# The rotary key as rows of the narrow tile, and a latent projection of six tiles

## The chip, the cores and the metric

One Trainium2 chip; the kernel runs on one of its cores. The metric is the device time of one execution in microseconds (us). The engines of the core are TensorE (PE; the loading of its weights is shown apart as PEld), VectorE (DVE), ScalarE (ACT), GpSimd (POOL), and SyncE (SP), which issues the DMAs.

## What is computed

A block of attention, state space and sparse experts comes first and is not touched. Then come two layers of a hybrid block over 512 tokens of width 1024. A layer normalises its input and projects it to the inputs of three mixers (SSD, MLA, gated delta rule); the change concerns some of these projections and the MLA mixer. Cut to that:

```python
xn = rmsnorm(x, norm1_g)
proj = xn @ w_in
(ssd_z, ssd_xbc, ssd_dt, mla_cq, mla_ckv, mla_kr, gdn_qkv, gdn_z, gdn_b, gdn_a, gate_logits) = split(proj)
# mla_cq: 512 columns, mla_ckv: 256, mla_kr: 64; ssd_dt: 16, gdn_b: 8, gdn_a: 8
k_pe = apply_rope(mla_kr, cos, sin)         # shared by all eight heads
q_pe = apply_rope(q[..., 128:], cos, sin)   # 64 columns of each head
sc = q_nope @ k_nope + q_pe @ k_pe          # then scaled, masked, softmax, @ v
dt   = softplus(ssd_dt + bias);  beta = sigmoid(gdn_b)
g    = -exp(a_log) * softplus(gdn_a + bias) # then cumulative sums in chunks
```

`apply_rope` turns the two halves of 32 columns: `[t1 cos - t2 sin, t2 cos + t1 sin]`.

## The kernel before

Activations lie with features on the 128 partitions and the 512 tokens along the row. A weight tile is 128 output features by 1024 inputs. Every projection runs through `linears`, which takes a list of `Linear` (name, weights, number of tiles, steps after the product) and walks over all their tiles with one step number `i`. For each tile SP loads 512 KB into a ring of four, ACT makes the high part of the weights (L540, `weight_high`, three buffers), DVE the low part (L552, `weight_low`, two buffers), and PE makes 24 products of 512 columns (three for each of eight chunks of 128 inputs: high by high, low by high, high by low; L103 to L105). DVE then reads the bank and scales it by `rstd`. In step `i` DVE first makes the low part of tile `i + 2`, which needs the product of tile `i` to be done (two buffers), then evicts tile `i`, then does its share of any norm that runs beside. PE's tile `i + 2` waits for that low part.

A `GroupNorm` beside the projections does not follow the tiles' names but the step number: with `at = 7` and eight groups its group g is squared (ACT) in step 7 + g, summed by a product on PE and rooted on ACT in step 9 + g, and inverted and applied on DVE in step 10 + g:

```python
g, rest = divmod(i - n - self.at, self.pace)   # GroupNorm.at_step, n = 0, 2, 3
...
v.reciprocal(root, root).then_inc(self.inverse, 1)   # L319
```

Three stages of a layer matter here.

*gdn_in* (17 tiles). Tile 0 is the "narrow" tile: its 128 columns hold the 16 columns of dt in rows 0 to 15, the 8 of beta from row 32, the 8 of a from row 64, and zeros elsewhere. `NarrowRows` (from L2209) turns these rows into softplus, sigmoid and cumulative sums beside the other 16 tiles, on DVE in steps 2, 4, 5 and 11, on ACT in 3, 9, 10 and 12. It makes the chunks' sums by `tensor_tensor_scan` over rows 0 to 31 and 64 to 95, four chunks each (L2280), and splits the result into high and low rows (`cum_parts`), from which `spread_row` (L2294) later copies one row over 128 partitions by a product with 64 partitions.

*gdn_tail* (31 tiles): 8 gate tiles, 7 tiles "mla_in" (4 for the query latents, 2 for the key and value latents, and one that holds the 64 rotary key columns twice, evicted to `small`), 8 tiles "gdn_z", 8 tiles "gdn_out". Each gdn_z tile is scaled by DVE (L2098), goes through a Silu on ACT (L2102), is multiplied into the normalised output of the delta rule on DVE (L2105), and split into a high part on ACT (L2109) and a low part on DVE (L2110). The first gdn_out tile takes these eight results as its eight chunks, in order. The group norm above, over the delta rule's output, runs beside this stage.

*mla_swapped* (in `latent_attention`, from L2558). Queries' rotary parts (`rotated`, four tiles) and the key (`small`) are multiplied by a constant matrix that swaps halves (`swap`, a full-precision product, L2563); DVE multiplies the result by the sines (L2583), the original by the cosines (L2584) and adds (L2587). Then the key is split in two copies, one with its lower 64 rows zero (`odd_key`, in `spare`) and one with its upper rows zero (`small`), for odd and even heads. PE also transposes the values, 8 chunks of 4 pieces (L2568), which ACT copies out. The stage ends when all engines are done with it; then the attention begins.

## Time and profile before

| | |
|---|---|
| median of 3 timed runs | 5157.57 us (5157.56 to 5158.48) |
| the profiled execution | 5149.14 us, of which span 5147.2 us |
| PE busy | 96% of the span |
| DVE, ACT, POOL busy | 56%, 35%, 14% |
| mean granted clock of TensorE | 0.983 |

The span runs from the first to the last instruction. Busy shares are means over stages with different limits; which engine the others wait for is read from the rows of each stage. A row of the timeline gives the start and the duration in us, the engine, the line of the code, what is written and read, and in brackets how long the engine was idle before it and what ended that.

### The profile page before, as it was taken

How to read it: one execution, taken by the hardware profiler on the slowest of the kernel's cores; microseconds unless marked ns; L12 is line 12 of the kernel's file. 1: busy time of each engine (PE TensorE's matmuls, PEld its weight loads, DVE VectorE, ACT ScalarE, POOL GpSimd, SP SyncE). 2: the span in 40 equal slices, each digit the busy share in tenths (PEclk: the TensorE clock that was granted, in tenths of full speed). 3: DMA queues.
4: the chain of work that ended last, by engine and by line, in shares of the span. 5: the costliest groups of instructions: out<-in, count | busy, mean ns of one | idle time of the engine just before them, and what ended most of it. 6: DMA issues, size and time to landing. Idle time of an engine off the chain costs nothing. (4 is left out here: it accounts for less than half of the span.)

```text
span 5147.2 us, 62486 instructions
## 1 busy us (share of the span) xinstructions
PE 4939.9 (96%) x24184; PEld 4029.3 (78%) x24184; DVE 2903.8 (56%) x5300; ACT 1800.2 (35%) x2840; POOL 704.3 (14%) x494
## 2 busy tenths in 40 slices
PE   8979999999999999998999999999989999999999
PEld 6438688888887888877887777888878877777887
DVE  6676568888403544456546555553474466565533
ACT  3314433333322322233333334342333333343422
POOL 4641002233240000000300001000003100011000
PEclk9989999999999999998999999999999999999999
DMA  2012133555546555531022121322210221213222
GB/s 107 25 45 95 49 112 116 188 184 187 181 152 216 188 196 191 193 135 42 1 80 73 61 74 49 112 91 98 90 54 1 74 72 64 70 54 107 90 99 82
DMA packets 231733, 527.60 MB, mean 103 GB/s; under 512 B 19600, under 2 KB 89488, under 8 KB 230032
## 3 DMA queue, kind: packets, MB, share of 16 engines
q1 hardware_dynamic: 231440, 523.61, 29.9%
q8 instruction: 194, 3.18, 0.3%
q14 instruction: 99, 0.81, 0.1%
HBM read 448.03 MB, written 75.50 MB: 102 GB/s over the span
## 5 line engine op out<-in xcount | busy, mean ns | idle before, releaser
L552 DVE TENSOR_TENSOR weight_low<-ring,weight_high 128x1024 fp32r<-128x1024 f32 (+2 forms) x606 | 709.2, 1170 | 1230.0 <-PE banks L105 1164.8
L540 ACT CAST weight_high<-ring 128x1024 fp32r<-128x1024 f32 (+2 forms) x728 | 728.2, 1002 | 546.9 <-PE banks L105 518.9
L103 PE MATMUL banks<-x_high,weight_high 128*128 128x512 f32 x1856 | 758.7, 409 | 30.2 <-DVE weight_low L552 17.1
L552 POOL TENSOR_TENSOR weight_low<-ring,weight_high 128x1024 fp32r<-128x1024 f32 x122 | 301.0, 2468 | 3288.6 <-PE banks L105 2135.5
L105 PE MATMUL banks<-x_high,weight_low 128*128 128x512 f32 x1856 | 727.4, 392 | 0.0
L104 PE MATMUL banks<-x_low,weight_high 128*128 128x512 f32 x1856 | 727.0, 392 | 0.0
L103 PEld LDWEIGHTS banks<-x_high,weight_high 128*128 128x128 f32 x1856 | 351.3, 189 | 123.1 <-issue 26.8
L104 PEld LDWEIGHTS banks<-x_low,weight_high 128*128 128x128 f32 x1856 | 351.3, 189 | 82.0 <-issue 10.6
L103 PE MATMUL banks<-xn_high,weight_high 128*128 128x512 f32 x1024 | 410.5, 401 | 0.7 <-ACT hT L1744 0.7
L105 PEld LDWEIGHTS banks<-x_high,weight_low 128*128 128x128 f32 x1856 | 350.8, 189 | 74.6
L103 PE MATMUL banks<-act_high,weight_high 128*128 128x512 f32 x1024 | 399.0, 390 | 5.6 <-DVE act_low L1976 5.6
L105 PE MATMUL banks<-xn_high,weight_low 128*128 128x512 f32 x1024 | 399.3, 390 | 0.0
L105 PE MATMUL banks<-act_high,weight_low 128*128 128x512 f32 x1024 | 399.1, 390 | 0.0
L104 PE MATMUL banks<-act_low,weight_high 128*128 128x512 f32 x1024 | 399.0, 390 | 0.0
L104 PE MATMUL banks<-xn_low,weight_high 128*128 128x512 f32 x1024 | 398.9, 390 | 0.0
L1947 ACT CAST act_high<-activations 128x512 fp32r<-128x512 f32 x126 | 78.8, 625 | 489.1 <-PE banks L105 485.1
L103 PEld LDWEIGHTS banks<-act_high,weight_high 128*128 128x128 f32 x1024 | 192.6, 188 | 46.4 <-issue 6.4
L105 PEld LDWEIGHTS banks<-xn_high,weight_low 128*128 128x128 f32 x1024 | 192.2, 188 | 40.7
L105 PEld LDWEIGHTS banks<-act_high,weight_low 128*128 128x128 f32 x1024 | 192.6, 188 | 40.1
L104 PEld LDWEIGHTS banks<-act_low,weight_high 128*128 128x128 f32 x1024 | 192.5, 188 | 40.1
L103 PEld LDWEIGHTS banks<-xn_high,weight_high 128*128 128x128 f32 x1024 | 192.8, 188 | 36.3 <-ACT hT L1744 0.9
L1855 DVE TENSOR_SCALAR first_hot<-iota,spare,rstd 128x128 f32<-128x128 f32 x512 | 185.5, 362 | 63.0 <-ACT rstd L1769 47.2
(638 smaller groups left out, 9099.1 us busy)
## 6 DMA issues: line engine op xcount, KB each, us to landing
ring<-in_peer_u SPq DMA_DIRECT2D x128, 512.0 KB, 3.3
ring<-in_peer_v SPq DMA_DIRECT2D x128, 512.0 KB, 3.4
acts<-dot_act SPq DMA_DIRECT2D x128, 256.0 KB, 2.0
gates<-gate_block SPq DMA_DIRECT2D x64, 512.0 KB, 4.6
ring<-in_w_up SPq DMA_DIRECT2D x64, 512.0 KB, 3.2
ring<-in_w_down SPq DMA_DIRECT2D x64, 512.0 KB, 3.2
activations<-acts SPq DMA_DIRECT2D x126, 256.0 KB, 3.7
gates_in<-gates SPq DMA_DIRECT2D x126, 256.0 KB, 3.9
```

What stands on the lines that cost most here:

```text
L103: nc.tensor.matmul(out, w_high, x_high, start=start, stop=False)
L104: nc.tensor.matmul(out, w_high, x_low, start=False, stop=False)
L105: return nc.tensor.matmul(out, w_low, x_high, start=False, stop=stop)
L540: self.nc.scalar.copy(self.wH[:, g % HIGHS, 0:kc * P], self.ring[:, g % SLOTS, 0:kc * P]).then_inc(self.high_made, 1)
L552: ops.tensor_tensor(self.wL[:, g % LOWS, 0:kc * P], self.ring[:, g % SLOTS, 0:kc * P], self.wH[:, g % HIGHS, 0:kc * P].bitcast(F32), ALU.s ...
L1855: v.tensor_scalar(hotA[:, m % HOTS, k, :], iota, first[:, n:n + 1], gateT[:, n:n + 1], ALU.is_equal, ALU.mult)
L1947: nc.scalar.copy(aH[:, n % 2, :], weighed_tile(n)).then_inc(act_high, 1)
```

## The change

The rotary key's 64 columns go into rows 64 to 127 of the narrow tile, which were zeros and the rows of a; those of a move to row 16, beside dt. "mla_in" is left with six tiles. `NarrowRows` copies the raw key rows into `small` in step 2, where they stay until the MLA; the scans run over rows 0 to 31 alone, and the high and low rows of the sums follow. In mla_swapped PE makes the two copies of the key from the 64 rows: two half-size products with the identity into bank 4, two with the swap matrix into bank 5. Then come the transposes of chunk 7, whose home is `spare` (DVE writes its first result there), then the four swaps of the queries, and then the other transposes. DVE waits for the first transposes, multiplies bank 4 by the cosines and bank 5 by the sines, goes on with the queries as before, and makes the two zeroed copies at the end.

The diff, cut to its core:

```diff
-DT_ROWS, BETA_ROWS, A_ROWS = 0, 32, 64
+DT_ROWS, A_ROWS, BETA_ROWS, KR_ROWS = 0, 16, 32, 64
...
-    Linear("mla_in", dram["w_mla_in"], layer * 7, 7, DC, xn, [...
+    Linear("mla_in", dram["w_mla_in"], layer * 6, 6, DC, xn, [...
...  NarrowRows, ACT, step at + 10
-            a.copy(cum_parts[64:96, :], self.cum_high[64:96, :])
...  NarrowRows, DVE, step at
             dve.wait_ge(self.source.done[-1], 1)
+            v.tensor_copy(small[KR_ROWS:P, :], x[KR_ROWS:P, :])
             v.tensor_scalar(self.neg_abs, x, -1.0, None, ALU.mult).then_inc(self.dve_step, 1)
...  step at + 2
             v.tensor_copy(small[0:32, :], x[0:32, :])
-            v.tensor_copy(small[64:128, :], x[64:128, :])
...  step at + 3
-            for rows in (slice(0, 32), slice(64, 96)):
-                for t in range(TT):
+            rows = slice(0, 32)
+            for t in range(TT):
...  step at + 9
-            for r in (slice(0, 32), slice(64, 96)):
-                v.tensor_tensor(cum_parts[r.start + 32:r.stop + 32, :], cum[r, :], self.cum_high[r, :].bitcast(F32), ALU.subtract)
+            v.tensor_tensor(cum_parts[32:64, :], cum[0:32, :], self.cum_high[0:32, :].bitcast(F32), ALU.subtract)
...  latent_attention, PE
-                for n, x in enumerate(turning):
-                    if n >= 3:
-                        pe.wait_ge(rotated_one, n - 2)
-                    nc.tensor.matmul(banks[4 + n % 3], cst("swap"), x, start=True, stop=True).then_inc(swapped, 1)
+                for n, by in enumerate((ident, cst("swap"))):
+                    for half in (slice(0, 64), slice(64, P)):
+                        last = nc.tensor.matmul(banks[4 + n][half, :], by[KR_ROWS:P, KR_ROWS:P], raw_key, start=True, stop=True)
+                    last.then_inc(swapped, 1)
                 for n, c in enumerate(order):
...
                     last.then_inc(turned, 1)
+                    for f in range(4) if n == 0 else ():
+                        if f >= 1:
+                            pe.wait_ge(rotated_one, f)
+                        nc.tensor.matmul(banks[4 + (f + 2) % 3], cst("swap"), rotated[:, f, :], start=True, stop=True).then_inc(swapped, 1)
...  latent_attention, DVE
+                dve.wait_ge(turned, 1)
+                dve.wait_ge(swapped, 1)
+                nc.vector.tensor_tensor(odd_key, banks[4], cosT, ALU.mult).then_inc(rotated_one, 1)
+                dve.wait_ge(swapped, 2)
+                nc.vector.tensor_tensor(key_sines, banks[5], sinT, ALU.mult).then_inc(rotated_one, 1)
...
-                dve.wait_ge(turned, 1)
-                nc.vector.memset(odd_key[0:64, :], 0.0)
-                link(nc.vector.tensor_tensor(odd_key[second, :], x[second, :], first_sines[second, :], ALU.add))
-                nc.vector.tensor_tensor(x[0:64, :], x[0:64, :], first_sines[0:64, :], ALU.add)
-                nc.vector.memset(x[second, :], 0.0)
+                link(nc.vector.tensor_tensor(small[first, :], odd_key[first, :], key_sines[first, :], ALU.add))
+                nc.vector.memset(small[second, :], 0.0)
+                nc.vector.memset(odd_key[first, :], 0.0)
+                nc.vector.tensor_tensor(odd_key[second, :], odd_key[second, :], key_sines[second, :], ALU.add)
...  delta_rule
-    spread_row(nc, banks[b], row_parts[1], A_ROWS, h, pick).then_inc(spread, 1)
+    spread_row(nc, banks[b], row_parts[1], 0, A_ROWS + h, pick).then_inc(spread, 1)
...  the weights' layout
+        w[:, KR_ROWS:P] = part(l, 5)
-        return _tiles(np.concatenate([part(l, 3), part(l, 4), kr, kr], axis=1))
+        return _tiles(np.concatenate([part(l, 3), part(l, 4)], axis=1))
```

How it moves instructions shows at three places. First DVE in gdn_tail of layer 0, where the latent tiles (`mla_c`, `small`) end and the gdn_z tiles begin (`mixed` is the norm's scratch, `hT` its result). Before:

```order
L319 RECIPROCAL mixed<-mixed 128x512
L322 SCALAR_TENSOR_TENSOR hT<-gdn_v,vec,mixed 128x512
L552 TENSOR_TENSOR weight_low<-ring,weight_high 128x1024
L2151 TENSOR_TENSOR small<-banks,rstd 128x512
L319 RECIPROCAL mixed<-mixed 128x512
L322 SCALAR_TENSOR_TENSOR hT<-gdn_v,vec,mixed 128x512
L552 TENSOR_TENSOR weight_low<-ring,weight_high 128x1024
L2098 TENSOR_TENSOR mixed<-banks,rstd 128x512
```

Now, at the same reciprocals:

```order
L319 RECIPROCAL mixed<-mixed 128x512
L322 SCALAR_TENSOR_TENSOR hT<-gdn_v,vec,mixed 128x512
L552 TENSOR_TENSOR weight_low<-ring,weight_high 128x1024
L2151 TENSOR_TENSOR mla_c<-banks,rstd 128x512
L319 RECIPROCAL mixed<-mixed 128x512
L322 SCALAR_TENSOR_TENSOR hT<-gdn_v,vec,mixed 128x512
L552 TENSOR_TENSOR weight_low<-ring,weight_high 128x1024
L2098 TENSOR_TENSOR mixed<-banks,rstd 128x512
L2105 TENSOR_TENSOR hT<-hT,mixed 128x512
L2110 TENSOR_TENSOR gdn_y_low<-hT,gdn_y_high 128x512
L319 RECIPROCAL mixed<-mixed 128x512
```

The step of `small` is gone, and the reciprocal that stood behind it stands behind the first gdn_z tile: four of the eight now lie among gdn_z tiles, where three did.

Second, PE in mla_swapped of layer 0. Before:

```order
L527 MATMUL banks<-ones 128x128 x9
L60 UNCONDITIONAL_BRANCH
L2558 UNCONDITIONAL_BRANCH
L2563 MATMUL banks<-small,consts_sb 128x512
L2563 MATMUL banks<-mla_rotated,consts_sb 128x512 x4
L2568 MATMUL banks<-ident,spare 128x128 x4
L2568 MATMUL banks<-ident,scratch 128x128 x28
```

Now:

```order
L527 MATMUL banks<-ones 128x128 x9
L60 UNCONDITIONAL_BRANCH
L2556 UNCONDITIONAL_BRANCH
L2560 MATMUL banks<-small,ident 64x512 x2
L2560 MATMUL banks<-small,consts_sb 64x512 x2
L2566 MATMUL banks<-ident,spare 128x128 x4
L2571 MATMUL banks<-mla_rotated,consts_sb 128x512 x4
L2566 MATMUL banks<-ident,scratch 128x128 x28
```

One product for the key became four of half size, and the transposes of chunk 7 (`spare`) moved ahead of the queries' products.

Third, DVE at the start of the same stage. Before:

```order
L2577 UNCONDITIONAL_BRANCH
L2583 TENSOR_TENSOR mla_probs<-banks,sinT 128x512
L2584 TENSOR_TENSOR small<-small,cosT 128x512
L2583 TENSOR_TENSOR mla_probs<-banks,sinT 128x512
L2584 TENSOR_TENSOR mla_rotated<-mla_rotated,cosT 128x512
L2587 TENSOR_TENSOR mla_rotated<-mla_rotated,mla_probs 128x512
```

Now:

```order
L2579 UNCONDITIONAL_BRANCH
L2585 TENSOR_TENSOR spare<-banks,cosT 128x512
L2587 TENSOR_TENSOR mla_probs<-banks,sinT 128x512
L2591 TENSOR_TENSOR mla_probs<-banks,sinT 128x512
L2592 TENSOR_TENSOR mla_rotated<-mla_rotated,cosT 128x512
L2594 TENSOR_TENSOR mla_rotated<-mla_rotated,mla_probs 128x512
```

DVE's first instruction now writes `spare` from bank 4, behind the transposes that read `spare`; the number of instructions up to the end of the stage is the same.

## Rows read from the trace of the kernel before

**Rows 1.** The page, part 1: busy us, share of the span, instructions.

```profile
PE 4939.9 (96%) x24184; PEld 4029.3 (78%) x24184; DVE 2903.8 (56%) x5300; ACT 1800.2 (35%) x2840; POOL 704.3 (14%) x494
```

**Rows 2.** Timeline, DVE, gdn_tail, gate and latent tiles: start us, duration us, instruction, [idle].

```profile
2662.86 1.23 DVE L552 TENSOR_TENSOR weight_low<-ring,weight_high 128x1024 fp32r<-128x1024 f32 x1 [3.61 <-PE banks L105]
...
2668.30 1.22 DVE L552 TENSOR_TENSOR weight_low<-ring,weight_high 128x1024 fp32r<-128x1024 f32 x1 [3.61 <-PE banks L105]
...
2705.44 1.23 DVE L552 TENSOR_TENSOR weight_low<-ring,weight_high 128x1024 fp32r<-128x1024 f32 x1 [0.46 <-PE banks L105]
...
2711.78 1.23 DVE L552 TENSOR_TENSOR weight_low<-ring,weight_high 128x1024 fp32r<-128x1024 f32 x1 [0.47 <-PE banks L105]
```

**Rows 3.** Timeline, DVE, gdn_tail, gdn_z tiles of layer 0.

```profile
2716.30 3.35 DVE L319 RECIPROCAL mixed<-mixed 128x512 f32<-128x512 f32 x1
...
2737.46 1.22 DVE L552 TENSOR_TENSOR weight_low<-ring,weight_high 128x1024 fp32r<-128x1024 f32 x1
...
2756.93 1.23 DVE L552 TENSOR_TENSOR weight_low<-ring,weight_high 128x1024 fp32r<-128x1024 f32 x1 [0.26 <-ACT weight_high L540]
...
2760.83 0.69 DVE L2110 TENSOR_TENSOR gdn_y_low<-hT,gdn_y_high 128x512 fp32r<-128x512 f32 x1 [0.68 <-ACT gdn_y_high L2109]
```

**Rows 4.** Timeline, PE, gdn_tail, after gdn_z begins.

```profile
2738.73 0.50 PE L103 MATMUL banks<-x_high,weight_high 128*128 128x512 f32 x1 [2.82 <-DVE weight_low L552]
...
2761.58 0.50 PE L103 MATMUL banks<-gdn_y_high,weight_high 128*128 128x512 f32 x1 [1.47 <-DVE gdn_y_low L2110]
```

**Rows 5.** Timeline, PE, gdn_in of layer 0.

```profile
2320.33 0.50 PE L103 MATMUL banks<-x_high,weight_high 128*128 128x512 f32 x1 [1.01 <-DVE weight_low L552]
...
2327.72 0.50 PE L103 MATMUL banks<-x_high,weight_high 128*128 128x512 f32 x1 [1.65 <-DVE weight_low L552]
```

**Rows 6.** Timeline, DVE, gdn_in of layer 0.

```profile
2312.31 1.23 DVE L552 TENSOR_TENSOR weight_low<-ring,weight_high 128x1024 fp32r<-128x1024 f32 x1 [1.34 <-ACT weight_high L540]
...
2318.09 0.42 DVE L2273 COPY small<-scratch 64x512 f32<-64x512 f32 x1
...
2319.05 1.23 DVE L552 TENSOR_TENSOR weight_low<-ring,weight_high 128x1024 fp32r<-128x1024 f32 x1
...
2323.68 2.73 DVE L2280 TENSOR_TENSOR_SCAN cum<-ones,scratch 32x128 f32<-32x128 f32 x8
2326.43 1.23 DVE L552 TENSOR_TENSOR weight_low<-ring,weight_high 128x1024 fp32r<-128x1024 f32 x1
```

**Rows 7.** Timeline, all engines, mla_swapped of layer 0.

```profile
2865.84 1.10 PE L2563 MATMUL banks<-small,consts_sb 128*128 128x512 f32 x2 [1.41 <-PEq L60]
2866.34 0.19 PEld L2563 LDWEIGHTS banks<-mla_rotated,consts_sb 128*128 128x128 f32 x1 [0.24 <-issue]
...
2866.77 0.19 PEld L2563 LDWEIGHTS banks<-mla_rotated,consts_sb 128*128 128x128 f32 x1 [0.24 <-issue]
2866.97 0.69 DVE L2583 TENSOR_TENSOR mla_probs<-banks,sinT 128x512 f32<-128x512 f32 x1 [3.39 <-PE banks L2563]
...
2869.04 0.49 PEld L2563 LDWEIGHTS banks<-mla_rotated,consts_sb 128*128 128x128 f32 x2 [0.36 <-DVE mla_probs L2583]
...
2870.84 4.01 ACT L2575 COPY mla_v<-banks 128x512 f32<-128x512 f32 x8 [7.78 <-PE banks L2568]
...
2878.68 0.48 DVE L2594 MEMSET small<- 64x512 f32 x1
...
2879.47 0.77 PE L1021 MATMUL banks<-mla_c,gdn_v 128*128 128x128 f32 x2 [5.61 <-PEq L60]
```

**Rows 8.** Waits, us 2711 to 2763: who waited for whom, us, times, longest.

```profile
ACT mixed L2102 <- DVE mixed L2098: 22.3, 8, 5.6
```

**Rows 9.** Timeline, PE, first attention stage.

```profile
208.47 1.12 PE L1021 MATMUL banks<-qkT 64*128 64x512 f32 x2
```

**Rows 10.** Timeline, PE, first stage of the delta rule, layer 0.

```profile
2407.82 0.79 PE L2297 MATMUL banks<-small_parts,row_pick 64*128 64x512 f32 x1
2407.82 0.79 PE L2297 MATMUL banks<-cum_parts,row_pick 64*128 64x512 f32 x1
```

More of the change, by code:

```diff
@@ L2143, in latents @@
                         def latents(f):
-                            return c6[:, f, :] if f < 6 else small[:]
+                            return c6[:, f, :]
                         with ExitStack() as tail:
@@ L2150, in second_block @@
                             linears(nc, "gdn_tail", [
-                                gate, Linear("mla_in", dram["w_mla_in"], layer * 7, 7, DC, xn, [("dve", True, lambda f, ps, s: nc.vector.tensor_tensor(latents(f), ps, rstd, ALU.mult))]),
+                                gate, Linear("mla_in", dram["w_mla_in"], layer * 6, 6, DC, xn, [("dve", True, lambda f, ps, s: nc.vector.tensor_tensor(latents(f), ps, rstd, ALU.mult))]),
                                 Linear("gdn_z", dram["w_gdn_z"], layer * 8, 8, DC, xn,
@@ L2154, in second_block @@
                                 out], weights, banks, ahead=Ahead(weights, dram["w_mla_uq"], layer * 12, 4), norms=[norm])
-                        latent_attention(nc, dram, layer, qT, latents, yT, xn, col, cst, ones, weights, rstd, banks, ident, scratch, tools, spare,
+                        latent_attention(nc, dram, layer, qT, latents, small, yT, xn, col, cst, ones, weights, rstd, banks, ident, scratch, tools, spare,
                                          cosT[:], sinT[:])
@@ L2276, in dve_at @@
         if i == self.at + 3:
-            for rows in (slice(0, 32), slice(64, 96)):
-                for t in range(TT):
-                    s = slice(t * P, (t + 1) * P)
-                    last = v.tensor_tensor_scan(cum[rows, s], ones[rows, :], e[rows, s], 0.0, ALU.mult, ALU.add)
+            rows = slice(0, 32)
+            for t in range(TT):
+                s = slice(t * P, (t + 1) * P)
+                last = v.tensor_tensor_scan(cum[rows, s], ones[rows, :], e[rows, s], 0.0, ALU.mult, ALU.add)
             last.then_inc(self.rows_ready, 1)
@@ L2516, in _, with latent_attention @@
                     nc.gpsimd.tensor_tensor(CE[:, h % 4, :], CE[:, h % 4, :], xp[:, 10 + h // 8, 0:T], ALU.mult).then_inc(c_scaled, 1)
-def latent_attention(nc, dram, layer, qT, latents, yT, xn, col, cst, ones, weights, rstd, banks, ident, scratch, tools, spare, cosT, sinT):
+def latent_attention(nc, dram, layer, qT, latents, small, yT, xn, col, cst, ones, weights, rstd, banks, ident, scratch, tools, spare, cosT, sinT):
     with ExitStack() as held:
@@ L2550, in latent_attention @@
         pr = sb("mla_probs", [P, 3, T])
-        first_sines, odd_key = pr[:, 2, :], spare[:, 1, :]
+        key_sines, odd_key = pr[:, 2, :], spare[:, 1, :]
         with stage(nc, "mla_swapped mla_turned mla_copied mla_rotated dve_step split_step") as (
                 block, swapped, turned, copied, rotated_one, dve_step, split_step):
-            turning = [latents(6)] + [rotated[:, f, :] for f in range(4)]
+            raw_key = small[KR_ROWS:P, :]
             order = (7, *range(7))
@@ L2579, in _ @@
                 link = Chain(dve, dve_step)
-                for n, x in enumerate(turning):
+                first, second = slice(0, 64), slice(64, P)
+                dve.wait_ge(turned, 1)
[3 more added lines that the diff above has]
+                nc.vector.tensor_tensor(key_sines, banks[5], sinT, ALU.mult).then_inc(rotated_one, 1)
+                for f in range(4):
+                    x, n = rotated[:, f, :], f + 2
@@ L2581, in _ @@
                     dve.wait_ge(swapped, n + 1)
[L2582 to L2583 removed]
+                    nc.vector.tensor_tensor(pr[:, f % 2, :], banks[4 + n % 3], sinT, ALU.mult).then_inc(rotated_one, 1)
                     link(nc.vector.tensor_tensor(x, x, cosT, ALU.mult))
                     dve.wait_ge(rotated_one, n + 1)
[L2586 to L2587 removed]
+                    link(nc.vector.tensor_tensor(x, x, pr[:, f % 2, :], ALU.add))
@@ L2588, in _ @@
                 link = Chain(dve, split_step)
-                x, second = latents(6), slice(64, P)
-                dve.wait_ge(turned, 1)
-                nc.vector.memset(odd_key[0:64, :], 0.0)
-                link(nc.vector.tensor_tensor(odd_key[second, :], x[second, :], first_sines[second, :], ALU.add))
-                nc.vector.tensor_tensor(x[0:64, :], x[0:64, :], first_sines[0:64, :], ALU.add)
-                nc.vector.memset(x[second, :], 0.0)
+                link(nc.vector.tensor_tensor(small[first, :], odd_key[first, :], key_sines[first, :], ALU.add))
@@ L3057, in mla_in @@
     def mla_in(l):
-        kr = part(l, 5)
-        return _tiles(np.concatenate([part(l, 3), part(l, 4), kr, kr], axis=1))
+        return _tiles(np.concatenate([part(l, 3), part(l, 4)], axis=1))
     d["w_mla_in"] = both(mla_in)
```

6 lines of the change are left out of this document (1 added, 5 removed).

## Prediction

> **What bounds the kernel now.** Read the page first: TensorE (PE) is busy for 4939.9 of 5147.2 us [rows 1], so a removed weight tile ought to come off the end. That is true only where PE never waits, so the next view is the timeline of the stages that the change touches, once for VectorE (DVE) and once for PE. Each layer has three of them. The two layers read alike, to a few hundredths of a us per step, so I work out layer 0 and double it.
>
> In the narrow-tile stage ("gdn_in") the reader is to see PE starting late after idle, released by DVE's low weight part [rows 5]: there DVE is behind, and it stays busy without a gap [rows 6]. In the stage that loses a tile ("gdn_tail") there are three stretches. The gate tiles go at PE's pace, 5.44 us a step (2662.86 to 2668.30 [rows 2]). The latent tiles go at 6.34 us (2705.44 to 2711.78 [rows 2]), since PE runs a product of the group norm behind each, and DVE still has 0.47 us of idle per step. In the gdn_z tiles DVE takes over: a step that holds the norm's reciprocal of 3.35 us lasts 8.56 us (three of them, 2711.78 to 2737.46 [rows 2, 3]), one without it 4.87 us (four, 2737.46 to 2756.93 [rows 3]). PE waits for DVE there, 2.82 us at one point, and 1.47 us for the last gdn_y_low at the end [rows 4]. In the stage that rotates the key ("mla_swapped") DVE is the last engine: it works from 2866.97 to 2879.16 (2878.68 plus 0.48), and PE resumes at 2879.47 after 5.61 us of idle [rows 7].
>
> **The change part by part, for one layer.**
>
> *The narrow tile's rows.* The rotary key rides in columns 64 to 127 of a tile that was multiplied whole anyway, so PE pays nothing. On DVE the 64-row copy of 0.42 us moves from step i = 4 to step i = 2, and four of eight scans go: they took 2.73 us together, so 1.37 us. The next low part but one (2319.05) comes 0.43 us sooner, since the copy no longer stands ahead of it. PE, which waited 1.01 us for it, starts at 2319.90 in place of 2320.33. The low part after that (2326.43) comes 0.43 + 1.37 = 1.80 us sooner and is done by about 2325.9; PE has by then finished its tile at 2327.72 - 1.65 - 0.43 = 2325.6 and still waits a little. So PE starts 1.80 us sooner [rows 5, 6], and no later tile of the stage waits: the whole rest moves by 1.80 us. The copy at its new place is hidden by the 1.34 us for which DVE waits at 2312.31 [rows 6]; if that cover went, it would cost its 0.43 us. Bounds: both waits gone, -2.7; nothing won and the copy paid, +0.4. I take **-1.8**, because both waits name DVE. A third subtraction on DVE and a 32-row cast on ScalarE (ACT) also go; both run while PE is the bound, and are worth nothing.
>
> *The seventh latent tile.* Gone are 24 products, one load, one high and one low part and one eviction: 5.44 us of PE. But the norm's eight reciprocals are tied to the step number, not to the tile, so the fourth last of them moves from a latent tile into a gdn_z tile. The gdn_z work on DVE begins one step sooner, at 2705.44 (no backlog: DVE was idle just before [rows 2]). It then lasts four steps of 8.56, three of 4.87, and the last 4.59 us to the end of gdn_y_low (2756.93 to 2761.52 [rows 3]): 53.4 us, so it ends at 2758.9 against 2761.5. The out projection's last chunk waits for exactly this [rows 4], and the eight out tiles behind it are unchanged. So **-2.6** and not -5.4: the other 2.8 us come back as PE idle. By PE alone the bound is -5.44; from the other side it is 0, if DVE's steps grew by as much as their earlier start saves. ACT gets two more table loads in these steps, which its idle covers: it waits 22.3 us for DVE over the eight gdn_z tiles [rows 8].
>
> *The rotation.* Before, the first product of 512 columns starts at 2865.84 and DVE's first instruction follows at 2866.97. Now DVE's first instruction also waits for chunk 7's four transposes, which stand behind four half-size key products. A full-precision product is two passes of 0.43 us (2866.34 to 2866.77), so 0.86 us. From the start of the last product's weights to the first thing that the transposes release (ACT's copy) it is 2870.84 - 2869.04 = 1.80 us. DVE therefore begins at 2865.8 + 3 x 0.86 + 1.8 = 2870.2, which is 3.2 us later [rows 7]. Its chain keeps 18 instructions of the same sizes, with one wait on itself less, so some 0.2 us shorter. PE's four query products run behind the transposes and are done before DVE asks; the 28 other transposes start by about 2873.5, and ACT's copies, 4.01 us for eight [rows 7], end by about 2877.6, well ahead of DVE's new end at 2882.2. So **+3.0**. What is queued behind DVE's wait is its whole chain, and PE, ACT and the attention behind it wait for that. No row shows a product of 64 x 64. A row with 64 partitions and 512 columns takes 1.12 us for its two passes [rows 9] and the 128-partition one 1.10 [rows 7], so halving the contraction saves nothing; at 1.12 each the term is +4.0. If the two halves of a pair ran beside each other completely, 1.7 us would go, and it is +1.3. I take 0.86 each, the row nearest in place.
>
> Where two neighbouring products use different halves of the partitions, the trace shows them starting together (both at 2407.82 [rows 10]). The Trainium skill (TensorEngine Tiling (Array Packing), Key Properties) says that tiles of a divided array run independently, and this pair agrees; but it also says that changing the tiling mode drains TensorE, which speaks against this change, and no run here shows that price. By the first rule the rotation costs +1.7 in place of +3.0. The key's two halves share their partitions and differ in columns, which no row here shows. The same rule takes something away: small_parts and cum_parts now share partitions, so that pair goes one after the other. This costs some 0.4 us per pair on PE, beside DVE work that is the bound there, so nothing.
>
> **Sum.** -1.8 - 2.6 + 3.0 = -1.4 us a layer, -2.8 us in all. Against the profiled execution, 5149.14 us (span 5147.2 and 1.9 around it), that is 5146.3. The timed runs lie 8.4 us above that execution (median 5157.57), so the predicted median is 5154.8.
>
> **Rivals.**
> *The halves run side by side.* In place of eight passes in a row, each pair's second half overlaps its neighbour's: five times 0.43 in place of eight, 1.3 us a layer. For it: the pair that starts together [rows 10]; against it: the common partitions. 2 x (-2.7) = -5.4: 5152.2.
> *The whole tile comes off.* If DVE hid the moved reciprocal, gdn_tail would give 5.44, and with the cheaper rotation 2 x (-1.8 - 5.4 + 1.7) = -11: 5146.6. Against it: DVE has no idle of 3 us in any gdn_z step with a reciprocal, and PE waits for it there [rows 4].
> *The half-size products are dear.* Place: the four key products ahead of DVE's chain, with nothing beside them. From 1.2 us a product (0.86 + 1.4 / 4) the change is slower than before. At twice 0.86 it is +3.4 more a layer, +4.1 in all: 5161.7. For it: a new array shape between two others; against it: the 1.12 us of a 64-partition product [rows 9].
> That the change isn't made as said is no case: the order shows one tile fewer and the moved reciprocal.
>
> **How the numbers follow.** The forecast gets 0.53, the side-by-side halves 0.25, the whole tile 0.09, the dear products 0.13. Adding the terms' ends gives 2 x (-2.7 - 5.4 + 1.3) = -14 to 2 x (0.4 + 0 + 4.0) = +9, so 5144 to 5166; for 8 in 10 I leave out the whole tile and the worse part of the dear products: 5148 to 5160. About 0.2% (10.3 us) can be told from no change: faster than 5147.3 is the whole tile's case, 0.09; slower than 5167.9 needs products at some 2.5 us each, 0.04; the rest, 0.87, is no change that can be told.
>
> **What would show it.** PE's second and third wait for a low part in gdn_in fall from 1.01 and 1.65 to about 0.6 and 0.3 us. Four gdn_z steps of 8.56 us in place of three, with PE idle about 2.6 and 2.8 us ahead of two of them, and the stage 2.6 us shorter. DVE's first instruction of mla_swapped some 4.4 us after PE's first product in place of 1.1, and PE's resumption 3 us later. The forecast is wrong if the gdn_z steps with a reciprocal get shorter than 8 us, or if the key products take less than 0.6 or more than 1.2 us each.

## The result and the profile after

The changed kernel takes 5148.45 us (median of 20 runs, 5137.56 to 5154.62) against 5154.77 us (median of 20, 5148.84 to 5166.62), 6.3 us less by the medians. The ratio over all these runs is 0.9983, 95% interval 0.9976 to 0.9989: 8.8 us less, between 5.7 and 12.4. The forecast was 2.8 us less, which lies outside. Its range for the time, 5148 to 5160, just holds the median of 5148.45.

The page of the profiled execution of after says almost nothing of this. Span and PE's row (busy us, share, instructions):

```profile
span 5148.6 us, 62390 instructions
...
PE 4940.1 (96%) x24148; PEld 4025.4 (78%) x24148; DVE 2899.2 (56%) x5286; ACT 1802.4 (35%) x2840; POOL 705.6 (14%) x494
```

PE is as busy as before [rows 1], although two weight tiles of 5.44 us have gone. The mean granted clock was 0.981 against 0.983, and PE at a lower clock is busy for longer (0.85 us in place of 0.43 for a pass of 512 columns in one of the experiments). One profile against one profile is no measure here; the stages must be read one by one.

**gdn_in.** VectorE's timeline (start, duration, instruction, [idle]) with the moved 64-row copy, then three low parts of weights; below it PE's two late starts (the timeline lists waits from 0.15 us on):

```profile
2304.93 0.42 DVE L2261 COPY small<-scratch 64x512 f32<-64x512 f32 x1
...
2312.46 1.22 DVE L552 TENSOR_TENSOR weight_low<-ring,weight_high 128x1024 fp32r<-128x1024 f32 x1 [0.79 <-ACT weight_high L540]
...
2318.66 1.22 DVE L552 TENSOR_TENSOR weight_low<-ring,weight_high 128x1024 fp32r<-128x1024 f32 x1
...
2324.57 1.19 DVE L552 TENSOR_TENSOR weight_low<-ring,weight_high 128x1024 fp32r<-128x1024 f32 x1
```

```profile
2308.25 0.50 PE L103 MATMUL banks<-x_high,weight_high 128*128 128x512 f32 x1 [0.47 <-DVE weight_low L552]
...
2319.94 0.50 PE L103 MATMUL banks<-x_high,weight_high 128*128 128x512 f32 x1 [0.47 <-DVE weight_low L552]
```

From the low part that waits for ACT's high part (2312.31 [rows 6], now 2312.46) to the low part behind the scans it was 14.12 us and is 12.11: 2.01 us less. PE waits 0.47 us in place of 1.01, and less than 0.15 in place of 1.65 [rows 5].

The copy of 0.42 us at its new place is not hidden altogether. It stands ahead of a low part for which PE now waits 0.47 us (2308.25). For the next low part VectorE waits for ACT in both kernels (0.79 us in place of 1.34), so PE, late by the copy, no longer has the wait of 0.27 us that it had there before:

```profile
2313.59 0.50 PE L103 MATMUL banks<-x_high,weight_high 128*128 128x512 f32 x1 [0.27 <-DVE weight_low L552]
```

Some 0.2 us of the new wait remain as a loss. What the whole edit gives shows at the end of the stage. From VectorE's eviction ahead of the copy (2301.33, before 2301.17) to the start of PE's last product of the stage, the 18 layers of the nine profiles of the two kernels (the others stand further below) have three lengths, by the mean granted clock of this stretch:

| granted clock | before, us | changed, us |
|---|---|---|
| 0.96 | 94.0 (3 layers) | 91.9 (3 layers) |
| 0.95 | 95.6 (2) | 93.5 (7) |
| 0.93 | 97.2 (3) | none; 95.1 with the norm at step 3 |

At the same clock the changed kernel is 2.1 us shorter each time.

**gdn_tail.** VectorE's timeline from the first gdn_z eviction, with the first and the last of the four reciprocals that now fall among them; then PE's three waits; then PE in two stretches (us, PE busy, granted clock, DMA share, GB/s):

```profile
2700.54 0.68 DVE L2098 TENSOR_TENSOR mixed<-banks,rstd 128x512 f32<-128x512 f32 x1
...
2703.91 3.35 DVE L319 RECIPROCAL mixed<-mixed 128x512 f32<-128x512 f32 x1
...
2729.57 3.34 DVE L319 RECIPROCAL mixed<-mixed 128x512 f32<-128x512 f32 x1
...
2749.37 0.68 DVE L2098 TENSOR_TENSOR mixed<-banks,rstd 128x512 f32<-128x512 f32 x1
```

```profile
2726.34 0.50 PE L103 MATMUL banks<-x_high,weight_high 128*128 128x512 f32 x1 [2.59 <-DVE weight_low L552]
...
2734.89 0.50 PE L103 MATMUL banks<-x_high,weight_high 128*128 128x512 f32 x1 [1.19 <-DVE weight_low L552]
...
2752.87 0.50 PE L103 MATMUL banks<-gdn_y_high,weight_high 128*128 128x512 f32 x1 [2.01 <-DVE gdn_y_low L2110]
```

```profile
2725.00:2729.00 4.00, 2.66 (x9) 0.84 0.37 130
2729.00:2733.00 4.00, 4.00 (x15) 0.74 0.00 1
```

From the first to the last gdn_z eviction it is 2749.37 - 2700.54 = 48.83 us, which is four steps of 8.56 and three of 4.87 (before: 45.15, three and four [rows 2, 3]). From the first gate eviction to the last out eviction the stage takes 172.11 us against 174.76: 2.65 us less. That PE waits only 1.19 us the second time is no gain: the clock had fallen to 0.84 and 0.74 in between, so PE itself was slower. A fall of the clock behind one of the two waits of 2.6 and 2.8 us stands in all ten layers of the changed kernel's five profiles, and in none of the eight of before (mean granted clock over the gdn_z tiles 0.97 against 1.00 in the first profiles). It costs this stage nothing, since VectorE is the last: the stage takes 172.10 to 172.14 us in all ten, 174.75 to 174.80 in the eight.

**mla_swapped.** All engines; the form "64*64 64x512" is a product of 64 by 64 with 512 columns:

```profile
2857.01 1.08 PE L2560 MATMUL banks<-small,ident 64*64 64x512 f32 x4 [1.35 <-PEq L60]
2857.47 0.17 PEld L2560 LDWEIGHTS banks<-small,consts_sb 64*64 64x64 f32 x2 [0.26 <-issue]
2857.89 1.05 PE L2560 MATMUL banks<-small,consts_sb 64*64 64x512 f32 x4
2857.90 0.17 PEld L2560 LDWEIGHTS banks<-small,consts_sb 64*64 64x64 f32 x2 [0.26 <-issue]
...
2858.88 0.66 PE L2566 MATMUL banks<-ident,spare 128*128 128x128 f32 x4
...
2859.57 0.69 DVE L2585 TENSOR_TENSOR spare<-banks,cosT 128x512 f32<-128x512 f32 x1 [4.76 <-PE banks L2566]
...
2871.93 0.77 PE L1021 MATMUL banks<-mla_c,gdn_v 128*128 128x128 f32 x2 [5.71 <-PEq L60]
```

The four key products, two passes each, start in four slots some 0.43 us apart, two passes in a slot: 1.87 us from 2857.01 to the transposes at 2858.88. VectorE starts 2.56 us after the first product (before 1.13) and PE resumes 14.92 us after it (before 2879.47 - 2865.84 = 13.63 [rows 7]). So the stage is 1.29 us longer, not 3.0.

Together 2 x (2.0 + 2.65 - 1.29) = 6.7 us less (6.9 with the 2.1 of gdn_in's end), inside the measured interval.

### The profile page after: what moved, and what is told of

The parts are those of the page before. It is cut to its first block and busy times, and to the rows that moved or that the text cites. A ratio compares the mean times of both kernels' runs of the same rounds, so it can differ in the third digit from the quotient of the medians.

```text
span 5148.6 us, 62390 instructions
## 1 busy us (share of the span) xinstructions
PE 4940.1 (96%) x24148; PEld 4025.4 (78%) x24148; DVE 2899.2 (56%) x5286; ACT 1802.4 (35%) x2840; POOL 705.6 (14%) x494
## 5 line engine op out<-in xcount | busy, mean ns | idle before, releaser
L103 PE MATMUL banks<-x_high,weight_high 128*128 128x512 f32 x1840 | 753.9, 410 | 29.2 <-DVE weight_low L552 15.8
L104 PEld LDWEIGHTS banks<-xn_low,weight_high 128*128 128x128 f32 x1024 | 192.8, 188 | 35.5
```

The lines of the kernel that those rows point to most:

```text
L103: nc.tensor.matmul(out, w_high, x_high, start=start, stop=False)
L104: nc.tensor.matmul(out, w_high, x_low, start=False, stop=False)
```

## The experiments

### The order of the key products

```diff
-for n, by in enumerate((ident, cst("swap"))):
-    for half in (slice(0, 64), slice(64, P)):
+for half in (slice(0, 64), slice(64, P)):
+    for n, by in enumerate((ident, cst("swap"))):
```

> The four half-size key products in another order: both of the lower half (by the identity, by the swap matrix), then both of the upper half. Nothing else is changed against the changed kernel. Theory (two neighbouring half-size products that read the same partitions and fill different column halves run side by side, 0.88 us a pair): now only the second and the third product are neighbours in different halves, so the four take three times 0.88 = 2.6 us in place of 1.8; VectorE's first instruction of the stage comes 2.56 + 0.88 = 3.4 us after TensorE's first product, and the end of its chain 0.9 us later against the stage's start than in the changed kernel, in each layer. Rival (the products go one after the other whatever the order, and the forecast was too high for another reason, such as a shorter way through the transposes): the order makes no difference, and VectorE still starts 2.56 us after the first product.

The timeline of this kernel, all engines, and one stretch of 0.3 us (us, busy and instructions of PE, PEld, DVE, ACT, POOL, clock, DMA share, GB/s):

```profile
2861.09 1.08 PE L2560 MATMUL banks<-small,ident 64*64 64x512 f32 x4 [1.33 <-PEq L60]
...
2861.98 1.06 PE L2560 MATMUL banks<-small,consts_sb 64*64 64x512 f32 x4
...
2863.66 0.69 DVE L2586 TENSOR_TENSOR spare<-banks,cosT 128x512 f32<-128x512 f32 x1 [4.74 <-PE banks L2567]
...
2876.02 0.77 PE L1021 MATMUL banks<-mla_c,gdn_v 128*128 128x128 f32 x2 [5.71 <-PEq L60]
```

```profile
2861.20:2861.50 0.30, 0.30 (x2) 0.09 (x3) 0.00 (x0) 0.00 (x0) 0.00 (x0) 1.00 0.00 0
```

VectorE starts 2.57 us after PE, not 3.4, and the stage takes 14.93 us: the order makes no difference, as the rival said. But its reason is wrong too, for two products are under way at once (x2 in a stretch shorter than a pass). The trace names both pairs of ident passes ahead of the swap passes, although the program has a swap product between them. Either the upper half's product overtook the one ahead of it, or the instructions reached TensorE in another order than the program's; the trace has the starts alone and can't tell these apart. The Trainium skill (TensorE: Matmul & The Clock Gate, Part 3: Packing small matmuls — row/col tiling) says that products start and end strictly in program order. If TensorE got them in the program's order, this run differs from that, and the measurement decides. That the pairs run side by side fits another sentence of the Trainium skill (TensorEngine Tiling (Array Packing), Key Properties), that different tiles of the array can load weights and multiply in parallel.

### All four products in one half

```diff
-for half in (slice(0, 64), slice(64, P)):
+for half in (slice(0, 64), slice(0, 64)):
```

> The changed kernel with all four half-size key products sent to the lower half of the banks' rows: the lower halves are computed twice and the upper halves are left out, so this part of the rotary key is not made. The order of the key products did not matter in the run before this one: with the products of the two halves no longer neighbours, TensorE still took 1.8 us for the four and VectorE started 2.57 us after the first. Theory (products that fill different column halves run side by side, neighbours or not; those that fill the same half go one after the other): now no two can overlap, the four take 4 x 0.88 = 3.5 us, and VectorE's first instruction comes 2.56 + 1.76 = 4.3 us after TensorE's first product; the stage is 14.92 + 1.76 = 16.7 us long. Rival (a product of 64 x 64 takes half the time of one of 128 x 128, whatever runs beside it): 1.8 us for the four, VectorE after 2.6 us, the stage 14.9 us as in the changed kernel.

Layer 1, all engines, then stretches as above, of layer 1 and of layer 0:

```profile
4287.58 1.90 PE L2560 MATMUL banks<-small,ident 64*64 64x512 f32 x4 [1.34 <-PEq L60]
4288.03 0.13 PEld L2560 LDWEIGHTS banks<-small,ident 64*64 64x64 f32 x1 [0.29 <-issue]
...
4289.32 1.88 PE L2560 MATMUL banks<-small,consts_sb 64*64 64x512 f32 x4
...
4291.82 0.69 DVE L2585 TENSOR_TENSOR spare<-banks,cosT 128x512 f32<-128x512 f32 x1 [6.43 <-PE banks L2566]
```

```profile
4287.65:4287.95 0.30, 0.30 (x1) 0.09 (x2) 0.00 (x0) 0.00 (x0) 0.00 (x0) 1.00 0.00 0
2858.00:2861.00 3.00, 2.88 (x4) 0.95 (x5) 0.00 (x0) 0.00 (x0) 0.00 (x0) 0.52 0.00 0
```

One pass at a time, eight slots of 0.43 us, also where the bank changes between ident and swap, and VectorE starts 4.24 us after the first product; the stage takes 16.61 us. In layer 0 the clock was at the lower level (0.52), each pass took 0.85 us and the stage 21.00. The rival falls: a half-size pass takes as long as a whole one, and the gain comes from the other half of the columns alone. The 4.24 us are the 4.4 that the prediction had for the changed kernel.

### The query first

```diff
+nc.tensor.matmul(banks[4], cst("swap"), rotated[:, 0, :], start=True, stop=True).then_inc(swapped, 1)
 for n, by in enumerate((ident, cst("swap"))):
     for half in (slice(0, 64), slice(64, P)):
-        last = nc.tensor.matmul(banks[4 + n][half, :], ...)
+        last = nc.tensor.matmul(banks[5 + n][half, :], ...)
...
 # VectorE: sines, cosines and sum of query tile 0, then the key's two products, then tiles 1 to 3
```

> The changed kernel with the product of the first query tile ahead of the key's four, and VectorE's three instructions for that tile ahead of the key's two; sums and sizes are the same. Theory (all that the rotation lost is that VectorE's chain begins 1.4 us later; its length is the same 12.1 us): VectorE starts some 1.1 us after TensorE's first product as it did before, the key's products and chunk 7's transposes are done within the first tile's 2.4 us, and the stage is 1.4 us shorter than in the changed kernel, in each layer: 2.8 us less in all, about 0.9995 of the changed kernel, ratio to before about 0.9977 to 0.9983. Rival (part of the loss comes from the extra waits inside VectorE's chain, or ScalarE's copies and the transposes set the end): the chain starts sooner but ends the same, and the stage keeps its length.

```profile
2860.67 1.10 PE L2558 MATMUL banks<-mla_rotated,consts_sb 128*128 128x512 f32 x2 [2.23 <-PEq L60]
...
2861.80 0.69 DVE L2586 TENSOR_TENSOR mla_probs<-banks,sinT 128x512 f32<-128x512 f32 x1 [4.20 <-PE banks L2558]
...
2864.31 0.69 DVE L2593 TENSOR_TENSOR spare<-banks,cosT 128x512 f32<-128x512 f32 x1 [0.49 <-PE banks L2567]
...
2874.62 0.76 PE L1021 MATMUL banks<-mla_c,gdn_v 128*128 128x128 f32 x2 [4.53 <-PEq L60]
```

VectorE starts 1.13 us after PE again, then waits 0.49 us for chunk 7's transposes, which stand behind the key's products. The stage takes 13.95 us: 0.97 of the 1.29 us come back. So the rotation's loss is VectorE's later start. Time: 5144.70 us, ratio 0.9983 (0.9974 to 0.9992); 1.9 us can't be seen there.

### The old work on the narrow tile's rows

```diff
-v.tensor_copy(small[KR_ROWS:P, :], x[KR_ROWS:P, :])     # step at
+v.tensor_copy(small[KR_ROWS:P, :], x[KR_ROWS:P, :])     # step at + 2
-rows = slice(0, 32)
+for rows in (slice(64, 96), slice(0, 32)):
```

> The changed kernel with the narrow tile's work on VectorE as it was in gdn_in: the 64-row copy stands again in step 4 and not in step 2, and four scans of 32 rows (whose results nobody reads) are made again ahead of the other four. Theory (the narrow tile's edit gives 2.1 us a layer, through the copy of 0.42 us and four scans of 0.34 us each ahead of two low weight parts): PE's waits ahead of gdn_in's third and fourth low part come back to 1.0 and 1.65 us, tile 8 starts 2.1 us later, and the time is 4.2 us above the changed kernel: ratio to before about 0.9991. Rival (the idle of PE in gdn_in is absorbed later, or the moved copy costs at its new place what it saves at the old): no later start of the stages behind gdn_in, 0.9983.

In its later place the copy takes rows that VectorE has already overwritten with a softplus, so the key is not the raw one. VectorE's timeline, then PE's waits:

```profile
2315.93 1.23 DVE L552 TENSOR_TENSOR weight_low<-ring,weight_high 128x1024 fp32r<-128x1024 f32 x1 [1.34 <-ACT weight_high L540]
...
2330.07 1.19 DVE L552 TENSOR_TENSOR weight_low<-ring,weight_high 128x1024 fp32r<-128x1024 f32 x1
```

```profile
2323.95 0.50 PE L103 MATMUL banks<-x_high,weight_high 128*128 128x512 f32 x1 [1.01 <-DVE weight_low L552]
...
2331.31 0.50 PE L103 MATMUL banks<-x_high,weight_high 128*128 128x512 f32 x1 [1.63 <-DVE weight_low L552]
```

The two waits are back to a hundredth or two of a us, and the stretch is 14.14 us again. To the end of gdn_in, read as above, it is 97.2 us at a granted clock of 0.93 and 95.5 at 0.95, the lengths of the kernel before. So the edit is worth 2.0 to 2.1 us a layer, and the rival, by which nothing of it reaches the end of the stage, falls. The time, 5157.44 us, ratio 1.0002 (0.9993 to 1.0012), is higher than the 0.9991 expected. The end of gdn_in stood at a lower clock in this profile (0.71 over 20 us, where the first profile of after has 0.82); whether the timed runs had that more often than those of the changed kernel isn't shown.

### The group norm four steps earlier

```diff
-... chunks_of(mixT), banks, 7)
+... chunks_of(mixT), banks, 3)
```

> The changed kernel with the group norm of gdn_tail started at step 3 in place of 7: its eight reciprocals fall in steps 6 to 13, two gate tiles and the six latent tiles, and none in a gdn_z step. Theory (the second half of the removed tile's 5.44 us was given back because one more reciprocal of 3.35 us fell in a gdn_z step that VectorE bounds): the first gdn_z eviction comes 4 x 0.90 = 3.6 us later, the seven steps between the gdn_z evictions go at TensorE's 5.44 us in place of 51.6 - 2.8 = 48.8 us in all, so 38.1, and the out tiles begin without the wait of 2.0 us; the stage is about 7.4 us shorter than in the changed kernel, 14.9 us over both layers: ratio to before about 0.9983 - 0.0029 = 0.9954. Rival (ScalarE, which then changes its tables between Sigmoid and Sqrt in gate steps, or VectorE's backlog in them, becomes the bound): gate steps with a reciprocal take up to 8.5 us in place of 6.34, two or three of them, and of the 7.4 us 1 to 5 remain.

> The kernel before (seven latent tiles) with the group norm at step 3 in place of 7. It tells how much of the time the tile itself is worth. Theory: the reciprocals leave the three dear gdn_z steps; 3 x 8.56 + 4 x 4.87 = 45.2 us become 7 x 5.44 = 38.1, the first eviction comes 3 x 0.90 = 2.7 us later, and the wait of 1.47 us ahead of the out tiles goes beside it; about 4.5 us a layer, 9 in all: ratio to before about 0.9983. The difference to the changed kernel with the same step is then 2 x (5.44 + 2.1 - 1.4) = 12 us. Rival (the whole tile can't come off even then): the two kernels with step 3 lie 6 us apart like the two with step 7, or the gate steps get longer by as much as the gdn_z steps get shorter, and the ratio is 1.000.

> The changed kernel with the group norm at step 3, a second time. Theory: ratio to before again 0.9952 within 0.0013, and about 0.9964 of the changed kernel that is timed beside it (2 x 8.0 us in gdn_tail, 117.8 + 2.7 in place of 128.6); gdn_tail's 117.8 us stand in both layers. Rival (the clock falls in the rotation stage, 15.86 us in place of 14.92 in both layers of its first profile, belong to this kernel): 15.8 us there again in both layers.

VectorE's timeline of the changed kernel with step 3: the first and the last reciprocal, the first and the last gdn_z eviction:

```profile
2656.71 3.34 DVE L319 RECIPROCAL mixed<-mixed 128x512 f32<-128x512 f32 x1
...
2701.08 3.34 DVE L319 RECIPROCAL mixed<-mixed 128x512 f32<-128x512 f32 x1
...
2706.26 0.68 DVE L2098 TENSOR_TENSOR mixed<-banks,rstd 128x512 f32<-128x512 f32 x1
...
2744.00 0.68 DVE L2098 TENSOR_TENSOR mixed<-banks,rstd 128x512 f32<-128x512 f32 x1
```

| first gate eviction to last out eviction, us | norm at step 7 | at step 3 | ratio to before at step 3 |
|---|---|---|---|
| before, seven latent tiles | 174.76 | 169.52 | 0.9973 (0.9963 to 0.9984) |
| changed, six | 172.11 | 164.05 | 0.9952 (0.9938 to 0.9965), again 0.9957 (0.9943 to 0.9971) |
| what the tile is worth | 2.65 | 5.47 | |

All eight reciprocals are done before the first gdn_z eviction, and the eight evictions lie 37.74 us apart in place of 48.83. PE has no wait left in the stage, so the whole tile of 5.44 us comes off. This shows what the prediction had argued: the missing half of the tile was one reciprocal that had moved into steps in which VectorE is the last. The gain of 8.06 us a layer over the changed kernel was 0.7 more than expected, and the kernel before gained 5.25 where 4.5 was expected. The rival with the ScalarE bound falls: gate steps with a reciprocal take 6.34 us. So does the one by which the whole tile can't come off, by the stage's length; the two ratios, 0.9952 and 0.9973, are too uncertain to tell 6 us from 12. In one thing the last expectation's rival holds: the rotation stage took 15.8 to 16.0 us in all four layers of the two profiles in place of 14.92, with the clock at 0.50 to 0.52 over the 3.1 us from the first of chunk 7's transposes on. So 2 us of the gain go there. The second timing gave 0.9973 of the changed kernel beside it (0.9957 over 0.9984), where 0.9964 was expected.

### Step 3 and the query first, transposes ahead of the key

> The kernel with the group norm started at step 3, and in the rotation stage this order on TensorE: first query tile, the four transposes of chunk 7, the key's four products, the other query tiles; VectorE does the first query tile ahead of the key. Theory: the stage of the rotation lost 1.29 us by the later start of VectorE's chain (13.63 to 14.92 us); with the query first it was 13.95 with a wait of 0.49 us for chunk 7's transposes, and with these ahead of the key's products that wait goes, so 13.5 us. Against the kernel with step 3 alone, whose stage was 15.86 because the granted clock fell to 0.54 in it, that is 1.4 to 2.4 us a layer, 2.8 to 4.7 in all, on 5127.0: about 5123, ratio to before 0.9942 to 0.9947. Rival (the shorter stage only moves the wait: TensorE's first product there comes later by as much, since ScalarE's high weight parts for the gate tiles end last in the stage before): 0.9952 as with step 3 alone.

> The kernel with the group norm at step 3 and the first query tile ahead of the key, a second time, beside the one with step 3 alone. Theory (its rotation stage is 13.61 against 14.92 us, and the 5 us by which it was slower in the first timing came from falls of the clock in the SSD stage, 4.2 us in each layer of its profile): 2.6 us less than the kernel with step 3 alone, ratio to before about 0.9947. Rival (the shorter stage brings more falls of the clock behind it): 0.9958 again, and the long SSD head of 42.1 us again in both layers.

```profile
2850.31 1.10 PE L2558 MATMUL banks<-mla_rotated,consts_sb 128*128 128x512 f32 x2 [1.24 <-PEq L60]
...
2853.50 0.69 DVE L2593 TENSOR_TENSOR spare<-banks,cosT 128x512 f32<-128x512 f32 x1
...
2863.92 0.77 PE L1021 MATMUL banks<-mla_c,gdn_v 128*128 128x128 f32 x2 [4.38 <-PEq L60]
```

No wait is left in VectorE's chain, and the stage takes 13.61 us in all four layers, as short as before the change. TensorE's first product comes no later, so the first expectation's rival falls. The time doesn't follow: 5131.94 us where 5123 was expected, ratio 0.9958 (0.9944 to 0.9971), and again 5131.82, 0.9961 (0.9947 to 0.9975), beside 5127.00 and 5134.89 of the kernel with step 3 alone. The head of the SSD stage (SSD is the first of the three mixers; its head is the time from VectorE's first to its last write of the masked `ssd_L`) took 42.1 us in three of its four layers and 40.5 in the fourth, in place of 37.9, as the second expectation's rival had it. That a shorter rotation stage brings this isn't shown: the kernel before, with 13.63 us, had a long head in one of eight layers, and with the norm at step 3, with 13.62 us, in none of two. The times of the two orders with step 3 can't be told apart; both beat the changed kernel.

### More profiles of the two kernels as they are

> The changed kernel once more, unchanged, for a second profile. Theory (in the first profile the granted clock fell to 0.50 at the head of the SSD stage in both layers, 4.2 us each, which the profile of before doesn't have; this differs from execution to execution and is not the change): the fall is missing in at least one layer, or stands elsewhere, and with the terms read so far (2.1 + 2.4 - 1.29 = 3.2 us a layer) the span is 5138 to 5145 us where it is missing in both. Rival (the change brings it, since SSD's spread rows come from another place): 4.2 us longer again in both layers, span 5147 to 5150.

> The kernel before, unchanged, for a second profile. Theory (the head of the SSD stage has two lengths, 37.9 and 42.1 us from its first to its last mask, by the granted clock, and both come in any kernel; so far the short one stood in 4 of 4 layers with the old rotation and in 8 of 16 with the new one): the stages that don't depend on the clock repeat to 0.1 us (gdn_tail 131.3 us from the first latent eviction to the last out eviction, the rotation stage 13.63), and the long SSD head may come in either layer. Rival (only the changed kernel has the long head): 37.9 us in both layers again.

> The changed kernel once more, timed against before on this chip, with a third profile. Theory (2.0 us in gdn_in, 2.65 in gdn_tail, minus 1.29 in the rotation: 3.4 us a layer, 6.8 in all, and nothing more): ratio 0.9987, and the interval, some 0.001 wide to each side, holds it. Rival (the change also makes the falls of the clock rarer or more frequent, by some 4 us in all): 0.9979 or 0.9995 at the centre. In the profile gdn_tail's 128.6 us and the rotation's 14.92 us stand again in both layers.

> The kernel before, unchanged, for a third profile. Theory (falls of the clock come in every kernel and are no step of the change): of the stretches that take two lengths, the SSD head (37.9 or 42.1 us) and the end of gdn_in, at least one differs from the two profiles so far in some layer. Rival (the change itself decides them): gdn_in's beginning to gdn_tail's beginning takes 199.7 and 195.3 us in the two layers again, and the SSD head 37.9 in both.

> The changed kernel, unchanged, for a fourth profile. Theory: the SSD head takes 37.9 or 42.1 us by no rule that the change sets (two profiles had it long in both layers, one short in both). Rival (the change makes it long, and the third profile was the exception): 42.1 us in both layers.

> The kernel before, unchanged, for a fourth profile. Theory and rival as for the third: with a long SSD head in any of its layers the rival that only the changed kernel has one falls; with 37.9 us in all eight layers it gains.

> The changed kernel, unchanged, for a fifth profile. Theory and rival as for the fourth; over the five profiles of each kernel the mean difference of the stretch from gdn_in to the end of the SSD head shows whether falls of the clock add to the 6.8 us of the three steps or take from it.

Ten us of the SSD stage in layer 0, from 2 us ahead of VectorE's first mask, of before, after and the third profile of after (columns as above):

```profile
3170.28:3180.28 10.00, 9.62 (x56) 6.49 (x55) 4.59 (x7) 8.43 (x26) 5.83 (x5) 1.00 0.01 2
```

```profile
3163.54:3173.54 10.00, 10.00 (x32) 6.63 (x32) 2.52 (x4) 6.73 (x21) 4.40 (x4) 0.55 0.01 2
```

```profile
3163.71:3173.71 10.00, 9.62 (x56) 6.50 (x55) 4.59 (x7) 8.42 (x26) 5.83 (x5) 1.00 0.01 2
```

The instructions are the same; at a clock of 0.55 PE gets 32 of them begun where it is 56 otherwise, and the head takes 42.1 us. From VectorE's second step on the narrow tile (L2624, now L2629) to the span's end (the 2296 to 2303 us ahead of it are not touched):

| | us in each profile | mean | SSD head long |
|---|---|---|---|
| before | 2851.0, 2851.1, 2848.7, 2857.9 | 2852.2 | 1 of 8 layers |
| changed | 2852.3, 2855.5, 2839.0, 2845.1, 2838.8 | 2846.2 | 4 of 10 layers |

The three touched stretches repeat to 0.1 us (the rotation in one layer excepted, where the clock fell in it). Where another stretch differs by more than 1 us from profile to profile, the granted clock in it differs too, as at the end of gdn_in. The second profile of the changed kernel, with a span of 5155.9 us, had the long head in both layers again, as its rival said; the third to fifth had none. That only the changed kernel has a long head is refuted by the fourth profile of before; that it has one more often can't be told from so few. The means differ by 6.0 us. The second timing of the changed kernel gave 0.9984 (0.9975 to 0.9993), so 3.6 to 12.9 us, which holds the sum of 6.7 as well.

## Why the prediction was right or wrong

- *gdn_in*, -1.8: right in the main, 0.2 to 0.3 us too small. The copy and the scans took 0.54 and 1.47 us out of the two steps, a little more than their own durations of 0.42 and 1.37. One reading missed: the copy at its new place was put down as hidden by VectorE's idle time of 1.34 us, but it delays the low part ahead of that idle time, and PE waits 0.47 us for it. It came out nearly free because PE's next wait of 0.27 us went.
- *gdn_tail*, -2.6: measured -2.65, with the four steps of 8.56 us as worked out, and the experiment with step 3 confirms that the rest was given back to VectorE.
- *The rotation*, +3.0: this is the step that failed. The four key products were put down as serial, "3 x 0.86", since they share their partitions. They run in pairs, because the halves fill different columns (all four in one half took 3.5 us), and cost 1.87 us. The measured 1.29 us is the lower end that the prediction had named for halves that overlap completely (VectorE 1.43 us later, its chain 0.14 shorter). The rival with the halves side by side, given 0.25, named what happened; its term was 1.7, as it let the two pairs cost five passes and not four. The nearest row in place was of products that fill all columns, and so could not tell.
- *What would make it wrong*: the bound named there, key products below 0.6 us each, was crossed: 1.87 / 4 = 0.47.
- *The switch between products of 64 by 64 and of 128 by 128*, for which the prediction had no price: in after the first transpose starts 0.52 us behind the start of the last key pass (2858.36 to 2858.88), where pass follows pass at 0.43. Some 0.1 us, and it is in the 1.29.
- *small_parts and cum_parts*, put down as serial and free. PE's timeline of after, first stage of the delta rule:

```profile
2406.03 0.79 PE L2295 MATMUL banks<-small_parts,row_pick 64*128 64x512 f32 x1
2406.63 0.49 PE L2295 MATMUL banks<-cum_parts,row_pick 64*128 64x512 f32 x1
```

  They started together before [rows 10]; now the second begins 0.60 us later, at the lower clock (0.33 at the full one, 2409.03 to 2409.36). The stage isn't longer: from the first of these rows to the first gate eviction it is 221.3 to 221.5 us before and 221.3 to 221.4 now, in layers with the same falls of the clock.
- *The starting point*: 8.4 us were added to the profiled execution since three runs had a median of 5157.57 us. Over 20 runs that median is 5154.77. Of the 6.4 us between forecast (5154.8) and result, 2.8 come from there and about 3.4 from the rotation. So the median's place inside the range says little for the terms.

Open: what decides where the clock falls, and whether the change alters how often it falls behind its stages. The fall among the gdn_z tiles comes with the change, and costs nothing there. With step 3 alone the clock fell in the rotation in four of four layers, and with the query first in the SSD head in four of four, but no run shows why. In the two kernels compared here single falls make a stage 1 to 4 us longer, in both. Differences of some 0.5 us a layer between the kernels behind the SSD head are not explained either.

## What to carry to other kernels

Before work is taken out of a queue, look at what is tied to a step number and into whose bottleneck it moves; moving the norm was worth more here than the whole change (14 to 16 us by the two timings against 9). Two products of 64 by 64 with 512 columns each cost the time of one where they fill different column halves of the array, in both orders tried; into the same half they cost both. Where single profiles differ by more than the change, compare stage lengths between fixed instructions at the same granted clock, which repeat to 0.1 us, and not spans.

## What was unexpected of the hardware

- Two products of 64 by 64 that read the same partitions run side by side where they fill different column halves: 1.87 us for four, also where the program has another product between the two of a pair, and 3.5 us for four in one half. Products of 64 partitions that fill all 128 columns and share their partitions wait for each other (0.60 us at the lower clock, 0.33 at the full one).
- The same instructions at the head of the SSD stage take 37.9 or 42.1 us, by a granted clock of 1.00 or 0.55 (levels of 2.4 and 1.2 GHz, mixed in the stretch), in different executions of one kernel. With the query first and the norm at step 3 it took 40.5 to 42.1 us in all four layers, and the 2.6 us that the rotation saved were not seen in the time.
- The end of gdn_in has three lengths, 94.0, 95.6 and 97.2 us before, by a mean granted clock of 0.96, 0.95 and 0.93; the change takes 2.1 us off each.
